# Order of the exponential and the copy on ScalarE in the attention steps of a hybrid decoder block

**Profiler page.** One profiled execution on the slowest core, in us unless ns is written; L12 is line 12 of the kernel. 1 busy time (PEld: TensorE's weight loads), 2 busy tenths in 40 slices (PEclk: granted clock), 3 DMA queues, 4 the chain that ended last, 5 costly groups with the idle time before them and its releaser, 6 DMA issues.

```text
span 3481.3 us, 38446 instructions
## 1 busy us (share of the span) xinstructions
PE 3110.9 (89%) x13944; PEld 2391.6 (69%) x13944; DVE 1650.1 (47%) x3339; ACT 1335.6 (38%) x2162; POOL 351.6 (10%) x457
## 2 busy tenths in 40 slices
PE   5999766787878888899699999999999999999998
PEld 4877644565656666688488865888658887488873
DVE  3112177688777877843233333333433333333333
ACT  3222156558474746755322232222322223122221
POOL 1333211230303031000000000000000000000000
PEclk9999867887879786799799999999999999999999
DMA  3111221111010100001532231332313233033210
GB/s 115 46 49 54 56 76 48 40 45 38 28 34 28 28 18 23 28 22 37 199 121 90 92 102 49 121 97 97 103 40 120 96 97 115 37 122 97 97 49 24
DMA packets 211405, 241.93 MB, mean 69 GB/s; under 512 B 57504, under 2 KB 158368, under 8 KB 211232
## 3 DMA queue, kind: packets, MB, share of 16 engines
q1 hardware_dynamic: 208928, 231.27, 21.0%
q10 hardware_dynamic: 2304, 8.39, 0.6%
HBM read 203.98 MB, written 35.65 MB: 69 GB/s over the span
## 4 chain that ended last, share of the span: by engine, by line
issue 58%; PE 24%; DVE 8%; ACT 5%; POOL 3%; DMA 1%; SPq 0%; POOLq 0%; DVEq 0%; ACTq 0%
PE bank L1454 9%; PE bank L1584 5%; PE bank L1564 4%; ACT kept L858 2%; POOL score L732 2%; PE bank L1500 2%; DVE kept L1165 2%; PE bank L1550 2%; PE bank L1501 1%; DVE probs L1146 1%; ACT probsT L911 1%; DVE too_few L1173 1%; DVE threshold L1182 1%; ACT probs L896 1%; POOL rstdC L771 1%
## 5 line engine op out<-in xcount | busy, mean ns | idle before, releaser
L1319 DVE TENSOR_TENSOR w_lo<-w_raw,w_hi 128x1024 fp32r<-128x1024 f32 x256 | 312.7, 1222 | 521.9 <-ACT w_hi L958 516.1
L1564 PE MATMUL bank<-values,probsT 128*128 128x64 f32 x2176 | 349.4, 310 | 178.1 <-ACT probsT L911 163.2
L958 ACT CAST w_hi<-w_raw 128x1024 fp32r<-128x1024 f32 x256 | 267.3, 1044 | 563.3 <-PE bank L1454 535.1
L1564 PEld LDWEIGHTS bank<-values,probsT 128*128 128x128 f32 x2176 | 326.2, 227 | 211.1 <-ACT probsT L911 202.2
L1454 PE MATMUL bank<-hn_hi,w_hi 128*128 128x512 f32 x1024 | 400.7, 391 | 16.2 <-DVE hn_lo L1336 11.0
L1454 PE MATMUL bank<-w_hi,hid_lo 128*128 128x512 f32 x1024 | 405.9, 396 | 0.0
L1454 PE MATMUL bank<-w_lo,hid_hi 128*128 128x512 f32 x1024 | 405.9, 396 | 0.0
L1454 PE MATMUL bank<-w_hi,hid_hi 128*128 128x512 f32 x1024 | 405.9, 396 | 0.0
L1454 PE MATMUL bank<-hn_lo,w_hi 128*128 128x512 f32 x1024 | 399.7, 390 | 0.0
L1454 PE MATMUL bank<-hn_hi,w_lo 128*128 128x512 f32 x1024 | 399.6, 390 | 0.0
L858 ACT ACTIVATE kept<-score,threshold 128x512 bf16<-128x512 f32 (+6 forms) x224 | 304.9, 1361 | 128.9 <-DVE threshold L1182 104.1
(11 more groups left out here) (175 smaller groups left out, 4683.3 us busy)
## 6 DMA issues: line engine op xcount, KB each, us to landing
w_raw<-in_w_up SPq DMA_DIRECT2D x64, 1024.0 KB, 5.5
w_raw<-in_w_down SPq DMA_DIRECT2D x64, 1024.0 KB, 5.0
x_in<-in_x SPq DMA_DIRECT2D x16, 512.0 KB, 4.7
q_t<-q_scratch SPq DMA_DIRECT2D x32, 256.0 KB, 3.6
x_t<-in_x SPq DMA_DIRECT2D x16, 512.0 KB, 4.2
h_scratch<-h_t SPq DMA_DIRECT2D x16, 512.0 KB, 2.9
hnT_scratch<-hn2T_t SPq DMA_DIRECT2D x16, 512.0 KB, 3.6
hn_lo<-hnT_scratch SPq DMA_DIRECT2D x4, 2048.0 KB, 11.8
```

What stands on the lines that cost most here:

```text
L958: nc.scalar.copy(w_hi[:, p % 4, :].rearrange("p (k f) -> p k f", f=piece_width(p)), raw_piece(p)).then_inc(w_hi_rdy, 1)
L1319: nc.vector.tensor_tensor(out_p, raw_piece(p), hi_p.bitcast(F32), ALU.subtract).then_inc(w_lo_rdy, 1)
L1564: last = nc.tensor.matmul(bank[:, 4, h * HEAD:(h + 1) * HEAD], probsT[:, m % 3, a * P:(a + 1) * P], values[:, kt, HEAD * kv:HEAD * (kv + 1 ...
```

**Old kernel.**

| What | Value |
|---|---|
| profiled execution | 3483.15 us, span 3481.3 us, mean granted clock 0.925 |
| busy over the span | PE 3110.9 us (89%), VectorE 1650.1 (47%), ScalarE 1335.6 (38%) |
| attention, 640 to 840 us | PE busy 154.80 of 200 us, VectorE 156.61, ScalarE 127.44, granted clock 0.81 |
| attention, 1240 to 1440 us | PE busy 170.18 of 200 us, VectorE 153.15, ScalarE 119.73, granted clock 0.80 |
| 700 to 1650 us | 88 exponentials (L896), median 1468 ns; 275 copies to `probsT` (L911), median 563 ns |
| waits for `probsT` over the whole span | 163.2 us of PE's idle time before L1564 |

**Computes.**

```python
score = jnp.einsum('bqh,bqhs->bqs', wb, jax.nn.relu(logits))      # 4 indexer heads
score = jnp.where(causal[None], score, -jnp.inf)
_, sel = lax.top_k(score, n_keep)                                 # n_keep = 256
...
s = jnp.einsum('bqgrd,bqkgd->bqgrk', qg, kg) * ATTN_SCALE         # 8 query heads, 2 kv heads
s = jnp.where(valid, s, -jnp.inf)
pr = jax.nn.softmax(s, axis=-1)
o = jnp.einsum('bqgrk,bqkgd->bqgrd', pr, vg)
...
mix = jnp.concatenate([attn_out, pool_out], axis=-1) @ w_o
h = h + rmsnorm(mix, g_mix_post)
hn = rmsnorm(h, g_mlp_pre)
h = h + rmsnorm(jnp.square(jax.nn.relu(hn @ w_up)) @ w_down, g_mlp_post)
```

**Change tried.** In every attention step the exponentials that the step holds now come ahead of the wait for the transposed block and of its copy. All else on ScalarE keeps its order, and the other engines' programs are the same.

```diff
             for m, (H, b) in enumerate(steps):
                 i, h = divmod(H, Q_HEADS)
                 w = blocks[i][b][1]
+                for next_H in exp_at[m]:
+                    exp(next_H)
                 act.wait_ge(pT_ps, m + 1)
                 if m >= 3:
                     act.wait_ge(pv_ps, m - 2)
                 nc.scalar.copy(probsT[:, m % 3, 0:w], bank[:, 1 + m % 3, 0:w]).then_inc(pT_ev, 1)
-                for next_H in exp_at[m]:
-                    exp(next_H)
                 if b == 0:
```

**Effect.** New time over old: 1.008, so slower.

The kernel became slower: 3510.32 us (median of 4 runs, 3506.11 to 3512.76) against 3481.83 us before, a ratio of 1.008 with a 95% interval of 1.0059 to 1.0101. The profiled execution took 3511.63 us.

A forecast was written before the change was run, and what follows sets the result against it. Up to about 1440 us no engine was taken as full, with TensorE, VectorE and ScalarE waiting in turn; afterwards TensorE alone. A 15 us loss less a 5 us gain made 10 us slower: 3494 us, between 3474 and 3520.

The forecast's parts named there:

- the direction: Whole kernel: slower by 10 us; chance of slower by over 0.3% 0.43, within 0.3% 0.40, faster by over 0.3% 0.17.
- no work is removed: Attention: the change only puts one exponential (1.58 us in a 1536-wide head) ahead of one copy per head.
- The last stretch: After 1440 us TensorE is busy for 194.63 of 200 us and sets the pace; the reorder is worth nothing there.
- The exponential's input: On ScalarE, the exponential's input is nearly always there; it waited 9.7 us in all.
- the sum: Whole kernel: 15 us lost at TensorE's stops against 5 us gained on ScalarE, 10 us slower.
- the cost: Copies where TensorE already stands: 22 of 88 exponentials meet a stop, about 0.7 us each, 15 us lost.
- a head at 1228 us: TensorE's 1.62 us wait grows by some 1.6 us, the next block's 1.07 us shrinks; about 0.7 us is left.
- the count: TensorE's 70 stops at 275 copies, taken over to the exponentials: some 22 of 88 meet a stop.
- the price: About 0.7 us lost per exponential that meets a TensorE stop, an estimate from the head at 1228 us.
- The gain term: ScalarE's 82.9 us idle before copies: about 27 us beside an exponential can be filled, much of it late; counted 5 us.

**Why the prediction had the direction right and the place and size wrong.**

**The main cause.** A head's keys are cut into one to four blocks; for each block ScalarE copies the transposed weights (into `probsT`) and TensorE then multiplies them with the values. In the heads with two blocks (tiles 4 to 7) the exponential of a coming head belongs to the step of the second block. The change puts it ahead of that block's copy, and TensorE was already standing there. ScalarE, for its part, stood idle before none of the 32 second copies in the trace of the kernel before, so it had no gap there for the exponential to fill. In 20 of these 32 heads the threshold rounds run, in which ScalarE counts scores in the search for the 256th largest one. In 18 of these 20 ("the 18 heads" from here on), TensorE waited at the second block's copy in 17 before the change, 30.2 us in sum, and in all 18 after it, 48.5 us (idle time before the product, L1564, added up by block in the two traces). With the new order in the two-block heads alone the kernel took 3510.9 us against 3481.7, the loss in full; in all other heads alone 3487.5 us, a ratio of 1.0007 whose interval (0.9998 to 1.0017) takes in 1, no change, and allows up to 6 us. And with all exponentials left in place, a spare ScalarE instruction of 0.83 us ahead of the second block's copy in 17 of these heads took the kernel from 3481.8 to 3503.5 us; ahead of the first block's copy it took 3489.4 us.

**What held.** The prediction said that no work is removed, that an exponential delays one copy, and that this is paid where TensorE already stands at that copy. The last stretch, where TensorE is busy for 194 of 200 us, was said to be worth nothing, and tiles 13 to 15 took 219.1 us before and 220.1 after. The exponential's input was nearly always there: it waited 9.7 us from 700 to 1650 us before and 15.9 after. The forecast was 3494 us, slower by 10, with a range of 3474 to 3520. The side was right; the measured loss of 28.5 us is almost three times the forecast, and the range holds it by its width and not by the sum.

**The step that failed: the cost, TensorE's stops spread evenly over all copies at 0.7 us each.** From 700 to 1650 us TensorE stopped 70 times at 275 copies; the prediction put a stop at 22 of the 88 exponentials there and took 0.7 us net for each, after a head at 1228 us: 15 us. In the trace of the kernel before, TensorE stopped at 15 of the 88 copies that the exponentials now delay: 13 in two-block heads, 2 in three-block heads, none in four-block heads. So the count was too high, even with the five of the 18 heads that lie before 700 us left out, and it was the price that fell short: with the new order in the 18 heads alone the kernel lost 23 us, 1.3 us a head. The price came from the wrong kind of head. The head at 1228 us has three blocks. There the exponential stands at the first block, where TensorE seldom waited, and the next block's wait shrinks when the first one's grows: in that head 1.62 became 3.21 us and 1.07 became nothing, 0.5 us net. Over all heads with three and four blocks the waits of first blocks rose from 5.3 to 20.9 us and those of second blocks fell from 44.8 to 34.6, third blocks from 28.3 to 24.1 (idle before L1564, by block). In sum that is 84.0 before and 85.5 after with the fourth blocks: nearly all is given back. In the two-block heads it is otherwise. The exponential came from a stretch with room, between the second copy and the next head's first, where TensorE waited 10.7 us in the 18 heads, into the stretch between first and second copy, which ScalarE had already made too long. Waits at second blocks grew by 18.3 us, and the first blocks gave 8.8 us back (10.7 to 1.9). TensorE's own work in these heads became 9.5 us longer besides.

**The sum, with the terms that the runs showed.** The exponentials ahead of copies in the 18 heads last 17.4 us in the trace of the kernel after. The 18 heads lie in two windows of the kernel before (us; PE, PEld, DVE, ACT, POOL busy; clock, DMA, GB/s):

```profile
657.00:731.00 74.00, 53.66 (x231) 40.45 (x232) 59.35 (x202) 58.07 (x112) 3.99 (x4) 0.73 0.16 40
791.00:871.00 80.00, 60.38 (x277) 44.98 (x277) 68.80 (x203) 67.30 (x112) 4.00 (x4) 0.78 0.14 37
```

The same work in the kernel after:

```profile
660.00:743.00 83.00, 55.77 (x230) 40.57 (x229) 59.44 (x202) 57.97 (x112) 3.99 (x4) 0.73 0.14 35
806.00:897.00 91.00, 67.74 (x275) 49.91 (x275) 69.09 (x203) 67.50 (x111) 4.00 (x4) 0.71 0.12 32
```

These heads took 20 us longer (174 against 154): 9.5 us of net waits at the two copies, and 9.5 us by which TensorE's busy time rose (123.51 against 114.04 us). Of the latter 7.4 us fall to the second window, where the granted clock fell from 0.78 to 0.71; in the first it stayed at 0.73. This is an account of two traces; no run changed the clock alone. With the new order in these 18 heads alone the kernel lost 23 us, with it in all two-block heads 29 us, so by difference the other 14 carry some 6 us.

**The gain term.** 5 us were expected from ScalarE's idle time before copies, of which a third, 27 us, was said to lie beside an exponential. It was 46.9 us, all of it at first copies of three- and four-block heads, and it shrank to 11.5 us (the idle time before all copies from 82.9 to 46.0). Yet with the new order in all heads but the two-block ones the kernel came out 0.07% longer (interval 0.02% shorter to 0.17% longer). The four-block tiles 12 to 15 did take 5.4 us less in the kernel after (335.2 against 340.6), but tiles 8 to 11 took 5.1 us more; two kernels that kept the old order in all these tiles show part of the same shift (5.5 and 4.7 us more, then 2.8 and 2.6 less), so how much of it the order brings is open. No gain was seen in the whole.

**Theories that fell on the way.** The first explanation was that an exponential costs wherever it lies between a threshold count and the next copy, and is free directly behind a copy. Directly behind the first block's copy it was not free: with it there in the two-block heads the kernel took 3492.7 us, and the 18 heads, where it waited for no row maximum, took 11.3 us longer in its trace. The second, that only the stretch from first to second copy is full, foresaw the medians of both runs with the spare instruction: 3489.4 us ahead of the first copy (though two of seven executions took 3500.5), 3503.5 ahead of the second. One run stays against it: with the exponential ahead of the first copy in the 18 heads the kernel took 3499.6 us where at most 3489 was foreseen; its traced execution, of 3492.6 us, lost 4.6 us in these heads, and the further 7 us of the other executions were not located. What is settled is the cost of a late second copy; that the stretch before the first copy is nearly free is supported, but not settled.

**ScalarE takes its work strictly in order**, which is why an exponential that nobody waits for yet can hold up a copy that TensorE needs: in the kernel after, the exponential runs from 819.30 us and the copy behind it starts at 820.33 us, 1.03 us later. The Trainium skill's page "Perfetto Trace Analysis", section "Tensor Engine Instruction (MATMUL, LD_WEIGHTS)", says so ("ACT/DVE/GPSIMD are strict FIFO"), and this trace agrees.

**What to carry to other kernels.**

Before moving work on an in-order engine, find for each consumer the instruction at which it already stands, by loop form and not as an average over all of them: in the two traces the same reorder was neutral in sum over the tiles with three and four blocks and cost 26 us in those with two. Of the places tried for the exponential in the two-block heads the old one was the fastest, directly behind the copy at which TensorE waited most, the second block's; directly behind the first block's copy, at which it waited little, was slower (3492.7 us). A spare instruction of known length, put ahead of one consumer at a time, measures which places have room, without moving any real work: here 21.7 us ahead of one copy and 7.7 us ahead of the other.

**What the runs showed of the hardware that was not expected.**

A longer wait cost more than its own length. A spare instruction of 0.83 us in each of 17 heads, 14 us in sum, ahead of the second block's copy, raised TensorE's waits there by 13.6 us and took the kernel 21.7 us further. With the change of order TensorE's busy time for the same work in tiles 4 to 7 rose from 224.66 to 238.22 us, while its granted clock fell from 0.82 to 0.79 over these tiles. The eight products of one head's second block show both levels, the kernel before first:

```profile
820.97 1.10 PE L1564 MATMUL bank<-values,probsT 128*128 128x64 f32 x8 [1.19 <-ACT probsT L911]
820.97:822.07 1.10, 1.10 (x9) 1.10 (x10) 1.00 (x5) 1.10 (x3) 0.00 (x0) 1.00 0.00 0
```

The kernel after:

```profile
840.82 1.97 PE L1564 MATMUL bank<-values,probsT 128*128 128x64 f32 x8 [2.13 <-ACT probsT L913]
840.82:842.79 1.97, 1.97 (x9) 1.97 (x10) 1.60 (x6) 1.47 (x3) 0.00 (x0) 0.50 0.00 0
```

They took 1.10 us before, behind a wait of 1.19 us and at a granted clock of 1.00, and 1.97 us after, behind a wait of 2.13 us and at 0.50. So about half of the 26 us shows as longer waits and half as slower TensorE work; that the longer waits brought the lower clock is a reading of these traces, not tested by itself. The busy times are to be read with care, since the ends of matmuls are modelled. The Trainium skill's page "TensorE: Matmul & The Clock Gate", section "What's actually happening", describes a clock that is throttled by default and released by activity, with two levels, 1.2 and 2.4 GHz; the two granted clocks here, 0.50 and 1.00, agree.
